# Early modulation in quarters of the channels with the latent projection between them; the gate's late modulation in the heads

## The chip, the cores and the metric

One core of one Trainium2 chip. The metric is the device time of one execution in microseconds, median of the runs shown. TensorE does the matrix products, VectorE (DVE) and ScalarE (ACT) the elementwise work, GpSimd (POOL) a little of it, and SyncE (SP) issues every load and store.

## What is computed

Two layers over 256 latent tokens (x) and 256 context tokens (ctx), width D = 2048, all float32. Layer 0 mixes tokens by latent attention, layer 1 by a Fourier mixing; each is followed by a gated convolutional feed-forward network. The part that the change touches is the start of layer 0:

```python
sh1, sc1, g1, sh2, sc2, g2 = _ada(c, ada_w[0], ada_b[0])          # silu(c) @ w + b, six vectors of 2048
csh1, csc1, ... = _ada(c_ctx, ada_w[0], ada_b[0])
hx = _rmsnorm(x, norm1_g[0]) * (1 + sc1) + sh1                      # latents
hc = _rmsnorm(ctx, norm1_g[0]) * (1 + csc1) + csh1                  # context
cq, ckv_x, kr_x = split(hx @ w_dqkv)                                # 512, 512, 64 columns
_,  ckv_c, kr_c = split(hc @ w_dqkv)
q = _rmsnorm(cq, g_q) @ w_uq                                        # 16 heads of 128 + 64 (rope)
k, v = split(_rmsnorm(ckv, g_kv) @ w_ukv)                           # 16 heads of 128 and 128, 512 keys
x = x + g1 * (softmax((q_n @ k_n + rope(q_r) @ rope(k_r)) * scale) @ v @ w_o)
```

Then `x = x + g2 * ffn(...)` with sh2 and sc2, the second layer with six vectors of its own, and a last norm.

## The kernel before

**Weights.** Every weight matrix is cut into chunks of 128x1024 float32 (512 KB). SyncE loads a chunk, ScalarE casts it to a rounded high part `w_hi` (L457), VectorE makes the low part `w_lo` by a subtraction (L687, "split"), and TensorE forms each product as three matmuls, high times high, low times high and high times low (L1134 to L1136). There are four slots for `raw`, `w_hi` and `w_lo` (RING = 4), so a chunk's cast waits until the chunk four before it has been used (`chunk_used`).

**Early stage.** The two early modulations (shift and scale of the first norm, for both streams) come in 64 chunks by a stream of their own, `early` (a ring of 8), in four groups of 16 chunks; a group is half of the channels of one of the two vectors. ScalarE casts (L489), VectorE splits (L743), and TensorE multiplies the chunk with the silu of the conditions into a bank of four rows (L1187). After a group ScalarE copies the four rows out (L497) and 16 short matmuls turn them into columns (L1175). In the first group TensorE also sums the squares of ctx and x (L1196), which ScalarE has formed in one piece for each stream ahead of the first cast; in the last two groups VectorE multiplies ctx and x by the inverse root (L762). Behind the last group VectorE adds the bias, makes `scl`, splits four weight chunks, and then forms 32 products with scale and shift (`first_pre`, L778) and 32 low parts (`first_lo`, L691), while ScalarE makes the high parts.

**Latent projection.** 18 chunks in nine tiles of 128 columns: four of `ckv` and one of the rope keys `kr`, with both streams, 16 products each; then four of `cq`, latents alone. VectorE copies each tile from its bank (L801, L806), GpSimd squares and adds it (L410 to L416), and one matmul with ones sums the squares over channels (L1155). Between the tiles VectorE does 32 modulation steps (`ada_step`, L712) for the gate G1 of block 0: a late chunk (`ada`, four slots) times silu(c), added to an accumulator. The accumulator is summed over its 128 rows by 32 one-column matmuls (`ada_sum(0)`, L1164) after the first values.

**Heads.** 16 steps, three passes of a loop over four and four more written out. In step n TensorE makes the keys and queries of head n + 1 (an odd step also the rope queries, which VectorE and ScalarE turn), then transposes the probabilities of head n against `diag`, a diagonal of inverse row sums made on VectorE (L1317 waits for `diag`, L918), then in an even step two heads' values, then scores of n + 1 (L1281 to L1286) and the output of n. VectorE begins each step with two modulation steps of block 1 (SC2), then takes the low parts `kn_lo` and `qn_lo`, `diag`, a weight split, the low parts of probabilities (`pt_lo`) and values, another split and the row maxima.

**What sets the order.** Each engine runs its own list in the order in which it is written; semaphores tie them. SyncE's list per head step is two late chunks (`follow_ada`), then two weight chunks (`follow_split`), each waiting until its slot is free. An `ada_step` and the head of VectorE's step read:

```python
                dve.wait_ge(ada_in[slot], 4 * (a - slot) + 16)
                ...
                dve.scalar_tensor_tensor(part, ada[:, slot, :], one(silu_c[:, bass.ds(k, 1), 0:1]), part,
                                         ALU.mult, ALU.add).then_inc(ada_used, 1)
...
                for e in range(2):
                    ada_step(1, n, 2 * s + e, ADA_AT[1] + 2 * n + e)
```

Behind the heads come the output projection, the feed-forward network, the Fourier layer and the second network; the change alters only counts there.

Of the kernel before, what the change touches and what calls it, by code (L numbers as in the profile page):

```python
# [22 lines left out]
P = 128  # L23
D = 2048
# [20 lines left out]
C_DQKV = 0  # L45
N_DQKV = 2 * 9
C_HEAD = C_DQKV + N_DQKV
# [16 lines left out]
MODS_EARLY = 2  # L64
HALVES = 4
N_EARLY = HALVES * KT


def backbone(nc, xT, ctxT, cond, ada_early, ada_late, ada_b, gains, lat_gains, weights, conv, consts, rope,
# [4 lines left out]
    with es:  # L74
# [9 lines left out]
        def place(name, shape, dtype=f32):  # L84
# [21 lines left out]
        sqt = place("sqt", [P, 2, SEQ])  # L106
        conv_at = cursor[0]
# [46 lines left out]
        early_rows = at("early_rows", [P, HALVES, CH], f32, phase_at)  # L154
# [38 lines left out]
        cond_in, x_in, ctx_in, small_in, conv_in, dft_in = (  # L193
            sem(n) for n in ("cond_in", "x_in", "ctx_in", "small_in", "conv_in", "dft_in"))
# [5 lines left out]
        early_hi, early_lo, early_used, rows_out, rows_turned = (  # L200
            sem(n) for n in ("early_hi", "early_lo", "early_used", "rows_out", "rows_turned"))
# [5 lines left out]
        sq0_done, xr_done = sem("sq0_done"), sem("xr_done")  # L207
        pre_done, h_hi_done, h_ready = sem("pre_done"), sem("h_hi_done"), sem("h_ready")
        lat_pre, lat_hi, lat_ready = sem("lat_pre"), sem("lat_hi"), sem("lat_ready")
        kr_rot, kr_step, kr_hi_done, kr_ready, kr_zero = (  # L210
            sem("kr_rot"), sem("kr_step"), sem("kr_hi_done"), sem("kr_ready"), sem("kr_zero"))
# [17 lines left out]
        T_UP0, T_DFT = 14, 14 + 2 * FT  # L229
# [6 lines left out]
        SQ_LAT, SQ_ADDS = 12, KT - 1  # L236
# [6 lines left out]
        def row(t, i):  # L243

            return one(t[:, bass.ds(i, 1), :])

# [19 lines left out]
        def _(sp):  # L266
# [4 lines left out]

            def follow_split(c, slot):
# [15 lines left out]
            sp.dma_start(const_s[:, :, :], consts).then_inc(small_in, 16)  # L288
# [4 lines left out]
            sp.dma_start(ctx_s[:, :, :], ctxT).then_inc(ctx_in, 16)  # L293
            sp.dma_start(x[:, :, :], xT).then_inc(x_in, 16)
            for e in range(EARLY_RING):
                sp.dma_start(early[:, e, :], ada_early[e, :, :]).then_inc(early_in[e], 16)
            with sp.Fori(1, N_EARLY // EARLY_RING) as i:
                for e in range(EARLY_RING):
                    sp.wait_ge(early_lo, EARLY_RING * (i - 1) + e + 1)
                    sp.dma_start(early[:, e, :], one(ada_early[bass.ds(EARLY_RING * i + e, 1), :, :]  # L300
                                                     .rearrange("o p n -> p o n"))).then_inc(early_in[e], 16)
            for c in range(RING):
                sp.wait_ge(early_lo, N_EARLY - EARLY_RING + c + 1)
                load_chunk(c, c)
            for s in range(RING):
                sp.wait_ge(early_lo, N_EARLY - RING + s + 1)
                sp.dma_start(ada[:, s, :], ada_late[s, :, :]).then_inc(ada_in[s], 16)
            for c in range(RING):
                follow_split(c, c % RING)

            a = 0
            for t in range(9):
                for _ in range((5, 4, 2)[(t > 3) + (t > 4)]):
                    follow_ada(a, a % RING)
                    a += 1
                for c in (2 * t + 4, 2 * t + 5):
                    follow_split(c, c % RING)

            for c in (22, 23, 24):
# [11 lines left out]
            with sp.Fori(0, 3) as i:  # L331
                heads(4 * i, None)
# [1271 lines left out]
```

## Time and profile before

| | us |
|---|---|
| median of 3 runs | 2355.03 (2353.98 to 2371.52) |
| the profiled execution | 2367.01, its span 2365.2 |
| TensorE busy | 2223.1 (94%) |
| VectorE busy | 1779.4 (75%) |
| ScalarE busy | 1117.2 (47%) |
| GpSimd busy | 180.6 (8%) |
| moved by DMA | 546.90 MB, 231 GB/s over the span |
| mean granted clock of TensorE | 0.965 |

The early stage runs to about 130 us of the profiled execution, the projection from there to the first scores at 273.46 us, the heads to 525 us. A row of a time line gives the start, the length of a run of like instructions, the engine, the line, what is written and read, the count ("x4"), and in brackets how long the engine had waited before it and for what. PEclk is the granted clock of TensorE as a share of full speed.

### The profile page before, as it was taken

The numbers are of one execution on the slowest core, as the hardware profiler recorded it, in microseconds if no ns is written. First come the engines' busy times: TensorE is split into PE (matmuls) and PEld (weight loads), VectorE is DVE, ScalarE is ACT, GpSimd is POOL, SyncE is SP. The second block draws the span as 40 slices with busy tenths as digits, with TensorE's granted clock in tenths as the row PEclk, the third lists the DMA queues.
The fourth block names the chain that finished last, engine by engine and source line by source line (L and its number), as shares of the span: only waits on it lengthen the run. The fifth ranks groups of instructions, "written<-read, shape, count | busy, mean of one in ns | idle before, by whom it ended". The sixth has DMA issues, their size and how long they took to land.

```text
span 2365.2 us, 47926 instructions
## 1 busy us (share of the span) xinstructions
PE 2223.1 (94%) x17414; PEld 2132.2 (90%) x17414; DVE 1779.4 (75%) x2221; ACT 1117.2 (47%) x1441; POOL 180.6 (8%) x152
## 2 busy tenths in 40 slices
PE   5888788989899999999999999989999999999997
PEld 3268777879899999999999998989999999999997
DVE  4999667669888888878868886988886664445665
ACT  5742344433456666633335534336666663334542
POOL 0013100004200000000000040430000000000013
PEclk9989899999899999989989999989999999999999
DMA  8957444339677888779977871867775554555553
GB/s 310 335 186 280 148 140 133 125 118 343 226 266 275 276 280 278 274 275 370 373 257 277 278 261 40 318 251 257 274 249 188 193 179 168 186 186 180 188 183 125
DMA packets 149967, 546.90 MB, mean 231 GB/s; under 512 B 17040, under 2 KB 17552, under 8 KB 149648
## 3 DMA queue, kind: packets, MB, share of 16 engines
q1 hardware_dynamic: 149904, 546.04, 66.6%
q8 instruction: 42, 0.69, 0.1%
q14 instruction: 21, 0.17, 0.0%
HBM read 543.88 MB, written 2.10 MB: 231 GB/s over the span
## 4 chain that ended last, share of the span: by engine, by line
PE 76%; DVE 12%; issue 6%; DMA 3%; ACT 2%; POOL 1%; DVEq 0%; SPq 0%; ACTq 0%; POOLq 0%
PE bank L1134 22%; PE bank L1136 22%; PE bank L1135 22%; DVE acc L712 3%; DVE w_lo L687 3%; DMA ada<-ada_late 2%; PE bank L1164 2%; PE bank L1140 2%; PE bank L1141 1%; PE bank L1142 1%; DVE w_lo L743 1%; PE bank L1187 1%; PE bank L1317 1%; PE bank L1196 1%; DMA x<-xT 1%
## 5 line engine op out<-in xcount | busy, mean ns | idle before, releaser
L457 ACT CAST w_hi<-raw 128x1024 fp32r<-128x1024 f32 x638 | 666.6, 1050 | 628.8 <-PE bank L1136 554.4
L1134 PE MATMUL bank<-h_hi,w_hi 128*128 128x256 f32 x3216 | 914.4, 284 | 22.8 <-DVE w_lo L687 17.8
L687 DVE TENSOR_TENSOR w_lo<-raw,w_hi 128x1024 fp32r<-128x1024 f32 x642 | 780.6, 1228 | 185.4 <-ACT w_hi L457 185.3
L1135 PE MATMUL bank<-h_lo,w_hi 128*128 128x256 f32 x3216 | 911.7, 283 | 0.0
L1136 PE MATMUL bank<-h_hi,w_lo 128*128 128x256 f32 x3216 | 911.3, 283 | 0.0
L1134 PEld LDWEIGHTS bank<-h_hi,w_hi 128*128 128x128 f32 x3216 | 614.8, 191 | 27.4 <-issue 24.6
L1135 PEld LDWEIGHTS bank<-h_lo,w_hi 128*128 128x128 f32 x3216 | 614.8, 191 | 0.0
L1136 PEld LDWEIGHTS bank<-h_hi,w_lo 128*128 128x128 f32 x3216 | 614.5, 191 | 0.0
L712 DVE SCALAR_TENSOR_TENSOR acc<-ada,silu_c,acc 128x1024 f32<-128x1024 f32 x320 | 428.6, 1384 | 13.8 <-issue 9.4
L1134 PE MATMUL bank<-a_hi,w_hi 128*128 128x256 f32 x1408 | 395.9, 281 | 1.7 <-DVE a_lo L691 1.7
L1136 PE MATMUL bank<-a_hi,w_lo 128*128 128x256 f32 x1408 | 396.0, 281 | 0.0
L1135 PE MATMUL bank<-a_lo,w_hi 128*128 128x256 f32 x1408 | 395.7, 281 | 0.0
L1134 PEld LDWEIGHTS bank<-a_hi,w_hi 128*128 128x128 f32 x1408 | 266.4, 189 | 2.1 <-DVE a_lo L691 2.1
L1135 PEld LDWEIGHTS bank<-a_lo,w_hi 128*128 128x128 f32 x1408 | 267.0, 190 | 0.0
L1136 PEld LDWEIGHTS bank<-a_hi,w_lo 128*128 128x128 f32 x1408 | 266.2, 189 | 0.0
L427 POOL TENSOR_TENSOR sqt<-x 128x256 f32 (+1 forms) x64 | 66.2, 1035 | 1950.5 <-DVE x L953 1950.4
L620 ACT ACTIVATE cv<-bank,conv_s 128x256 f32<-128x256 f32 x176 | 98.7, 561 | 171.3 <-PE bank L1136 171.3
L1000 DVE SCALAR_TENSOR_TENSOR cv<-bank,conv_s,cv 128x255 f32<-128x255 f32 x176 | 84.4, 480 | 71.0 <-ACT cv L620 71.0
L1003 DVE SCALAR_TENSOR_TENSOR cv<-bank,conv_s,cv 128x255 f32<-128x255 f32 x176 | 85.0, 483 | 26.3 <-DVE cv L1000 15.6
L743 DVE TENSOR_TENSOR w_lo<-early,w_hi 128x1024 fp32r<-128x1024 f32 x64 | 75.6, 1221 | 32.2 <-ACT w_hi L489 31.8
L691 DVE TENSOR_TENSOR a_lo<-ga,a_hi 128x256 f32 x88 | 37.4, 425 | 60.6 <-ACT a_hi L626 60.6
L1187 PE MATMUL bank<-w_hi,silu_s 128*4 128x512 f32 x128 | 46.2, 444 | 38.6 <-DVE w_lo L743 38.0
(185 smaller groups left out, 2436.0 us busy)
## 6 DMA issues: line engine op xcount, KB each, us to landing
raw<-weights SPq DMA_DIRECT2D x642, 512.0 KB, 4.6
ada<-ada_late SPq DMA_DIRECT2D x320, 512.0 KB, 4.9
early<-ada_early SPq DMA_DIRECT2D x64, 512.0 KB, 5.1
ctx_s<-ctxT SPq DMA_DIRECT2D x1, 2048.0 KB, 7.8
x<-xT SPq DMA_DIRECT2D x1, 2048.0 KB, 12.2
outT<-h_pre SPq DMA_DIRECT2D x4, 512.0 KB, 2.7
dft_s<-dft SPq DMA_DIRECT2D x1, 768.0 KB, 7.7
conv_s<-conv SPq DMA_DIRECT2D x2, 176.0 KB, 3.7
```

What stands on the lines that cost most here:

```text
L427: pool.tensor_tensor(sqt[:, s, :], xm, xm, ALU.mult).then_inc(sqt_done, 1)
L457: act.copy(w_hi[:, slot, :], raw[:, slot, :]).then_inc(hi_done, 1)
L620: act.activation(cv[:, s, g, :], bank[(T0 + 2 * s + g) % 4][:, 0:SEQ], ACT.Identity, bias=taps[:, :, 3], scale=taps[:, :, 1]).then_inc(mid ...
L687: dve.tensor_tensor(w_lo[:, slot, :], raw[:, slot, :], w_hi[:, slot, :].bitcast(f32), ALU.subtract)\
L712: dve.scalar_tensor_tensor(part, ada[:, slot, :], one(silu_c[:, bass.ds(k, 1), 0:1]), part, ALU.mult, ALU.add).then_inc(ada_used, 1)
L743: dve.tensor_tensor(w_lo[:, slot % RING, :], early[:, slot, :], w_hi[:, slot % RING, :].bitcast(f32), ALU.subtract).then_inc(early_lo, 1)
L1000: dve.scalar_tensor_tensor(v[:, 1:SEQ], b[:, 0:SEQ - 1], t[:, :, 0], v[:, 1:SEQ], ALU.mult, ALU.add).then_inc(left_done, 1)
L1003: dve.scalar_tensor_tensor(v[:, 0:SEQ - 1], b[:, 1:SEQ], t[:, :, 2], v[:, 0:SEQ - 1], ALU.mult, ALU.add).then_inc(tile_taken, 1)
L1134: pe.matmul(out, wh, hi_part, start=first, stop=False)
L1135: pe.matmul(out, wh, lo_part, start=False, stop=False)
L1136: return pe.matmul(out, wl, hi_part, start=False, stop=last)
L1187: mm = pe.matmul(bank[2 * (h % 3) + b][0:4, :], silu_s[:, k, :], w[:, e % RING, b * 512:(b + 1) * 512], start=(k == 0 and w is w_hi), stop ...
```

## The change

The early modulation is put in another order: a quarter is now 16 chunks with both shift and scale for a quarter of the channels. `prologue()` lists the 82 chunks of early stage and projection in one stream of weights: in quarters 2 to 4 two chunks of the latent keys and values, for the channels of the quarter before, follow the twelfth and the fourteenth early chunk; then come two chunks of rope keys, the last two of `ckv`, and eight of `cq`. Both streams of a product go into one bank of 512 columns (`both_streams`). The modulated input is formed for a quarter of the channels at a time: one fused product with scale and inverse root (`first_pre`), the high part on ScalarE with the shift as a bias (`first_hi`), the low part fused with the shift (`first_lo`), at the chunks that PRE_AT, HI_AT and LO_AT name. The loads of ctx and x stand between the first chunks, those of the small tables behind the eighth. The squares of ctx and x are formed in quarters on ScalarE between casts. The squares of the latents move from GpSimd to ScalarE, and a matmul of each of four tiles sums them (`lat_sum`); `ckv` and `cq` are normalised straight from their banks. The first values are made in two halves round the sum for the queries, and the keys ahead of the rope queries.

The gate's 32 modulation steps go from the projection to the heads: each of the 16 head steps does four, block 0 in heads 0 to 7, block 1 in heads 8 to 15. The sum of block 0, its bias and the clearing of the accumulators for block 1 stand at the start of head 8. All 16 head steps are written out, and so is GpSimd's loop over residual squares. The counts of semaphores are renumbered.

The diff, cut to its core:

```diff
+def prologue():
+    plan = []
+    for g in range(QUARTERS):
+        for k in range(KT):
+            plan.append(("ada", g, k))
+            if g and k in (11, 13):
+                plan.append(("ckv", g - 1, (k - 11) // 2))
+    plan += [("kr", 0, 0), ("kr", 0, 1), ("ckv", QUARTERS - 1, 0), ("ckv", QUARTERS - 1, 1)]
+    return plan + [("cq", t, e) for t in range(LT) for e in range(2)]
...
+        PRE_AT = {4: (0, 1), 5: (2, 3), 6: (4,), 7: (5,), 8: (6,), 9: (7,)}
+        HI_AT = {5: (0, 1), 6: (2, 3), 7: (4,), 8: (5,), 9: (6,), 10: (7,)}
+        LO_AT = {5: (0,), 6: (1, 2), 7: (3,), 8: (4,), 9: (5,), 10: (6,), 11: (7,)}
...
@@ SyncE @@
                 for s in range(4):
-                    for e in range(2):
-                        follow_ada(ADA_AT[1] + 2 * (n0 + s) + e, (2 * s + e) % RING)
+                    for e in range(4):
+                        follow_ada(4 * (n0 + s) + e, e)
                     for e in range(2):
...
@@ GpSimd @@
-            for n, (T, src, dst) in enumerate(srcs):
-                pool.wait_ge(tile_taken, T + 1)
...
-                pool.tensor_tensor(sqt[:, n % 2, :], src, src, ALU.mult).then_inc(sqt_done, 1)
...
@@ ScalarE @@
+            for c, (kind, g, k) in enumerate(PLAN):
+                split_early(c)
...
+                if kind == "ada" and g:
+                    if k == 1:
+                        rows(g - 1)
+                    for j in HI_AT.get(k, ()):
+                        first_hi(g - 1, j)
...
+                if kind == "cq" and (g, k) in ((0, 1), (1, 0)):
+                    act.wait_ge(chunk_used, C_OF["ckv", QUARTERS - 1, g] + 1)
+                    for t in (2 * g, 2 * g + 1):
+                        act.activation(acc0[:, t * NTOK:(t + 1) * NTOK], bank[t][:, :], ACT.Square).then_inc(lat_sq, 1)
...
@@ VectorE @@
+            def first_pre(g, j):
+                k, context = QK * g + j // 2, j % 2 == 0
+                dst, src, i, cols = (ctx_s, ctx_s, 1, slice(0, SEQ)) if context else (h_pre, x, 0, slice(SEQ, NTOK))
+                dve.scalar_tensor_tensor(dst[:, k, :], src[:, k, :], scl[:, i, k:k + 1], rstd[:, cols],
+                                         ALU.mult, ALU.mult).then_inc(pre_done, 1)
...
-                for _ in range((5, 4, 2)[(t > 3) + (t > 4)]):
-                    ada_step(0, a // 2, a % 4, a)
-                    a += 1
...
                 first, second = [(C_HEAD + 7 + 2 * s + e) % RING for e in range(2)]
-                for e in range(2):
-                    ada_step(1, n, 2 * s + e, ADA_AT[1] + 2 * n + e)
+                if n == HEADS // 2:
+                    mods(0)
+                    clear_accs(1)
+                for e in range(4):
+                    ada_step(2 * n // HEADS, 2 * (n % (HEADS // 2)) + e // 2, e, 4 * n + e)
...
-            with dve.Fori(0, 3) as i:
-                for s in range(4):
-                    step(4 * i + s, s, 2 * i + (s + 1) // 2, -1, None)
-            for s in range(4):
-                step(12 + s, s, 6 + (s + 1) // 2, (s > 1) + (s > 2) - 1, C_WO + 3)
+            for n in range(HEADS):
+                step(n, n % 4, (n + 1) // 2, (n > 13) + (n > 14) - 1, C_WO + 3)
...
@@ TensorE @@
+            def both_streams(out, slot, u, k):
+                product(out[:, 0:SEQ], slot, u, hc_hi[:, k, :], hc_lo[:, k, :], k == 0, False)
+                return product(out[:, SEQ:NTOK], slot, u, h_hi[:, k, :], h_lo[:, k, :], False, k == KT - 1)
...
-            def norm_sum(cols, need):
-                pe.wait_ge(sq_done, need)
-                pe.matmul(bank[6][:, 0:cols], ones, sq[:, 0:cols], start=True, stop=True)\
-                    .then_inc(norm_summed, 1)
+            def lat_sum(squares, cols, need):
+                pe.wait_ge(lat_sq, need)
+                for t in range(LT):
+                    mm = pe.matmul(bank[6][:, 0:cols], ones, squares[:, t, :], start=(t == 0), stop=(t == LT - 1))
+                mm.then_inc(norm_summed, 1)
...
             pe.wait_ge(lat_ready, LT)
-            values(0, C_HEAD % RING, C_HEAD, 0)
-            ada_sum(0)
+            values(0, C_HEAD % RING, C_HEAD, 0, (0,))
+            lat_sum(cq_sq, SEQ, 2 * LT)
+            values(0, C_HEAD % RING, C_HEAD, 0, (1,))
+            keys((C_HEAD + 2) % RING, C_HEAD + 2, 2)
             pe.wait_ge(lat_ready, 2 * LT)
             rope_queries((C_HEAD + 1) % RING, C_HEAD + 1, 2)
-            keys_queries((C_HEAD + 2) % RING, C_HEAD + 2, 2, 0)
+            queries((C_HEAD + 2) % RING, 0)
...
+                if n == HEADS // 2:
+                    ada_sum(0)
                 if last < 1:
-                    keys_queries(slots[odd], c + odd, q if odd else q - 2, q - 2 if odd else q - 1)
+                    keys(slots[odd], c + odd, q if odd else q - 2)
+                    queries(slots[odd], q - 2 if odd else q - 1)
```

How it moves instructions:

VectorE, the first pass of the head loop, in the kernel before (`acc_58` is the accumulator of the late modulation; 2 steps of block 1 stand here; `raw` holds weight chunks):

```order
L712 SCALAR_TENSOR_TENSOR acc_58<-ada,silu_c,acc_58 128x1024 x2
L859 ISA
L691 TENSOR_TENSOR kn_lo<-bank,kn_hi 128x512
L861 REGISTER_ALU
L691 TENSOR_TENSOR qn_lo<-bank,qn_hi 128x256
L914 REGISTER_ALU
L915 RECIPROCAL rinv<-psum_row 128x2
L918 TENSOR_SCALAR diag<-const_s,rinv 128x128 x2
```

and the same head step in the changed kernel, where it is no longer in a loop:

```order
L745 SCALAR_TENSOR_TENSOR acc_58<-ada,silu_c,acc_58 128x1024 x4
L724 TENSOR_TENSOR kn_lo<-bank,kn_hi 128x512
L724 TENSOR_TENSOR qn_lo<-bank,qn_hi 128x256
L969 RECIPROCAL rinv<-psum_row 128x2
L972 TENSOR_SCALAR diag<-const_s,rinv 128x128 x2
L720 TENSOR_TENSOR w_lo<-raw,w_hi 128x1024
```

Four modulation steps (of block 0 here) now stand where two stood, ahead of the low parts of the keys and queries and of `diag`.

VectorE in the early stage of the kernel before, the body of the loop over the last two quarters' worth of chunks:

```order
L743 TENSOR_TENSOR w_lo<-early,w_hi 128x1024
L762 ISA
L762 TENSOR_TENSOR ctx_s<-ctx_s,rstd 128x256
L762 ISA
L762 TENSOR_TENSOR h_pre<-x,rstd 128x256
L742 REGISTER_ALU
L743 TENSOR_TENSOR w_lo<-early,w_hi 128x1024
```

and in the changed kernel from the fourth chunk of a quarter on:

```order
L790 TENSOR_TENSOR mod_c<-bank,bias_s 128x2x4
L791 TENSOR_TENSOR mod<-bank,bias_s 128x2x4
L794 SCALAR_TENSOR_TENSOR scl<-mod_c,gain_s 128x4
L794 SCALAR_TENSOR_TENSOR scl<-mod,gain_s 128x4
L777 TENSOR_TENSOR w_lo<-early,w_hi 128x1024
L802 SCALAR_TENSOR_TENSOR ctx_s<-ctx_s,scl,rstd 128x256
L802 SCALAR_TENSOR_TENSOR h_pre<-x,scl,rstd 128x256
L777 TENSOR_TENSOR w_lo<-early,w_hi 128x1024
L802 SCALAR_TENSOR_TENSOR ctx_s<-ctx_s,scl,rstd 128x256
L802 SCALAR_TENSOR_TENSOR h_pre<-x,scl,rstd 128x256
L810 SCALAR_TENSOR_TENSOR hc_lo<-ctx_s,mod_c,hc_hi 128x256
```

The modulation of the quarter before, its products and its low parts (`hc_lo`, `h_lo`) now stand between the splits of the running quarter; before, all of them stood behind the last early split.

## Rows read from the trace of the kernel before

**Rows 1.** The page: the chain's shares by engine (part 4); the late loads (part 6).

```profile
PE 76%; DVE 12%; issue 6%; DMA 3%; ACT 2%; POOL 1%; DVEq 0%; SPq 0%; ACTq 0%; POOLq 0%
...
ada<-ada_late SPq DMA_DIRECT2D x320, 512.0 KB, 4.9
```

**Rows 2.** Stretches: us, busy PE, PEld, DVE, ACT, POOL (x), PEclk, DMA, GB/s.

```profile
0.00:54.80 54.80, 30.13 (x128) 18.23 (x128) 20.80 (x21) 28.59 (x26) 0.20 (x4) 1.00 0.83 318
129.60:160.80 31.20, 23.51 (x126) 19.48 (x127) 27.97 (x74) 18.75 (x39) 0.00 (x0) 0.78 0.26 89
163.00:200.00 37.00, 37.00 (x316) 37.00 (x315) 35.70 (x30) 6.32 (x6) 19.16 (x15) 1.00 0.92 320
283.50:525.00 241.50, 211.30 (x1417) 191.00 (x1417) 166.37 (x290) 98.06 (x188) 0.00 (x0) 0.99 0.40 131
```

**Rows 3.** Chain, early stage: start, length, engine, result, line, instructions.

```profile
25.53 0.92 PE bank L1187 x4
...
60.40 1.87 PE bank L1175 x16
```

**Rows 4.** TensorE in time order, second quarter's start (start, length, what it waited for).

```profile
54.82 0.63 PE L1187 MATMUL bank<-w_hi,silu_s 128*4 128x512 f32 x2 [2.48 <-DVE w_lo L743]
```

**Rows 5.** VectorE in time order, third quarter: two splits.

```profile
87.69 2.35 DVE L743 TENSOR_TENSOR w_lo<-early,w_hi 128x1024 fp32r<-128x1024 f32 x2
```

**Rows 6.** VectorE in time order, a later normalisation: three fused products.

```profile
633.23 1.27 DVE L979 SCALAR_TENSOR_TENSOR h_pre<-x,scl,rstd 128x256 f32<-128x256 f32 x3
```

**Rows 7.** ScalarE in time order, end of the third quarter.

```profile
101.86 1.05 ACT L497 COPY early_rows<-bank 4x512 f32<-4x512 f32 x2 [4.82 <-PE bank L1187]
102.81 3.88 ACT L489 CAST w_hi<-early 128x1024 fp32r<-128x1024 f32 x4
```

**Rows 8.** VectorE in time order, latent projection: copies of tiles, gate's steps.

```profile
160.78 0.76 DVE L801 COPY ckv<-bank 128x256 f32<-128x256 f32 x2
...
204.35 0.75 DVE L801 COPY kro<-bank 128x256 f32<-128x256 f32 x2
205.01 4.87 DVE L712 SCALAR_TENSOR_TENSOR acc<-ada,silu_c,acc 128x1024 f32<-128x1024 f32 x4
```

**Rows 9.** Chain, end of the projection: the gate's sum, the first scores.

```profile
257.04 3.48 PE bank L1164 x32
...
273.46 0.47 PE bank L1281
```

**Rows 10.** TensorE in time order: sum of squares of the query latents.

```profile
248.11 1.20 PE L1155 MATMUL bank<-sq,const_s 128*128 128x256 f32 x2 [7.22 <-POOL sq L416]
```

**Rows 11.** VectorE in time order: an even and an odd head step.

```profile
310.88 2.47 DVE L712 SCALAR_TENSOR_TENSOR acc<-ada,silu_c,acc 128x1024 f32<-128x1024 f32 x2
...
314.37 0.42 DVE L691 TENSOR_TENSOR qn_lo<-bank,qn_hi 128x256 fp32r<-128x256 f32 x1 [0.42 <-ACT qn_hi L538]
314.90 0.48 DVE L918 TENSOR_SCALAR diag<-const_s,rinv 128x128 f32<-128x128 f32 x2
...
328.93 2.48 DVE L712 SCALAR_TENSOR_TENSOR acc<-ada,silu_c,acc 128x1024 f32<-128x1024 f32 x2
...
333.92 0.48 DVE L918 TENSOR_SCALAR diag<-const_s,rinv 128x128 f32<-128x128 f32 x2
...
336.77 0.42 DVE L691 TENSOR_TENSOR qr_lo<-tq,qr_hi 128x256 fp32r<-128x256 f32 x1
```

**Rows 12.** Waits of TensorE in the heads: us, count, longest.

```profile
PE bank L1317 <- DVE diag L918: 23.0, 16, 3.9
```

**Rows 13.** Stretches round two idle times of TensorE (columns as in rows 2).

```profile
232.64:234.98 2.34, 0.01 (x2) 0.03 (x1) 2.34 (x3) 1.04 (x1) 2.34 (x1) 1.00 0.56 184
234.98:240.00 5.02, 5.02 (x42) 5.02 (x43) 4.93 (x5) 0.34 (x1) 3.78 (x4) 1.00 0.92 322
270.48:273.46 2.98, 0.00 (x1) 0.03 (x1) 2.29 (x6) 2.02 (x3) 0.00 (x0) 1.00 0.00 0
274.70:277.70 3.00, 3.00 (x9) 2.35 (x8) 2.61 (x3) 0.27 (x1) 0.00 (x0) 0.50 0.57 175
```

More of the change, by code:

```diff
@@ L329, in heads @@
                             follow_split(C_HEAD + 7 + 2 * (n0 + s) + e, (C_HEAD + 7 + 2 * s + e) % RING)
-            with sp.Fori(0, 3) as i:
-                heads(4 * i, None)
-            heads(12, C_WO + 3)
+            for n0 in range(0, HEADS, 4):
+                heads(n0, C_WO + 3)
             sp.wait_ge(t_done, 2 * HEADS)
@@ L520, in _, with cq_square @@
                     act.copy(kr_hi[ROPE:P, 1, :], kro[ROPE:P, :]).then_inc(kr_hi_done, 1)
+                if kind == "cq" and (g, k) == (2, 1):
+                    std(2, NTOK)
+            def cq_square(t):
+                act.wait_ge(chunk_used, C_OF["cq", t, 1] + 1)
+                act.activation(cq_sq[:, t, :], cq_bank(t), ACT.Square).then_inc(lat_sq, 1)
+            cq_square(0)
+            cq_square(1)
+            for m in range(LT):
+                act.wait_ge(lat_pre, m + 1)
+                act.copy(ckv_hi[:, m, :], ckv[:, m, :]).then_inc(lat_hi, 1)
+            split(C_HEAD, C_HEAD)
+            split(C_HEAD + 1, C_HEAD + 1)
+            cq_square(2)
+            split(C_HEAD + 2, C_HEAD + 2)
+            split(C_HEAD + 3, C_HEAD + 3)
+            cq_square(3)
             std(3, SEQ)
@@ L839, in _ @@
+            for m in range(LT):
+                dve.wait_ge(lat_hi, m + 1)
+                lo_of(ckv_lo[:, m, :], ckv[:, m, :], ckv_hi[:, m, :], lat_ready)
+            for c in range(C_HEAD, C_HEAD + RING):
+                split(c, c % RING)
             dve.wait_ge(norm_summed, NRM_Q + 1)
@@ L937, in step @@
                 lo_of(row(h_lo, n), bank[3][:, 0:SEQ], row(h_hi, n), o_taken)
[L939 to L943 removed]
+            for n in range(HEADS):
+                step(n, n % 4, (n + 1) // 2, (n > 13) + (n > 14) - 1, C_WO + 3)
             mods(1)
@@ new lines, in rope_keys, with latent_q @@
+            def rope_keys(c, half):
+                pe.wait_ge(lo_done, c + 1)
+                for u in range(8):
+                    k = 8 * half + u
+                    if k == 4:
+                        turn(QUARTERS - 1)
+                    if k >= KT - QK:
+                        pe.wait_ge(h_ready, 2 * (k + 1))
+                    mm = both_streams(bank[6][:, :], c % RING, u, k)
+                mm.then_inc(chunk_used, 1)
+            def latent_q(c, t, half):
+                pe.wait_ge(lo_done, c + 1)
+                for u in range(8):
+                    k = 8 * half + u
+                    mm = product(cq_bank(t), c % RING, u, h_hi[:, k, :], h_lo[:, k, :], k == 0, k == KT - 1)
+                mm.then_inc(chunk_used, 1)
@@ L1332, in step @@
                 mm.then_inc(o_done, 1)
-            with pe.Fori(0, 3) as i:
-                for s in range(4):
-                    step(4 * i + s, s, 2 * i + (s + 1) // 2, -1)
-            for s in range(4):
-                step(12 + s, s, 6 + (s + 1) // 2, (s > 1) + (s > 2) - 1)
+            for n in range(HEADS):
+                step(n, n % 4, (n + 1) // 2, (n > 13) + (n > 14) - 1)
             ada_sum(1)
```

538 lines of the change are left out of this document (263 added, 275 removed).

## The prediction

> **What bounds the kernel now.** I read the windows by stage first, then the waits of TensorE, then time lines of VectorE at the places that the change touches. The chain that ended last is three quarters TensorE work [rows 1], so a stage shrinks only where TensorE waits. It waits in two of the stages that the change touches. From 129.6 to 160.8 us, between the last early chunk and the first latent tile, it is busy for 23.5 of 31.2 us and much of that at half clock (0.78 granted), while VectorE makes the modulation, four splits and 64 small operations in a row [rows 2]. In the heads it is busy for 211.3 of 241.5 us, and 23.0 us of the rest are 16 waits for `diag` of VectorE [rows 2, 12]. In the middle of the latent projection it does not wait: 37.00 of 37.00 us [rows 2], although VectorE does the gate's modulation steps there.
>
> **The quarters.** Beside the 18 latent chunks the plan has the same 64 early chunks, and per quarter (2 to 4) 16 early and two latent ones. Prices: early chunk on TensorE 0.92, turn of the rows 1.87 [rows 3]; split on VectorE 2.35/2 = 1.17 [rows 5]; the fused product or low part of a 256-wide tile 0.40, from three in 1.27 with the first at 0.48 [rows 6]; cast 3.88/4 = 0.97, alone 1.05, and the two row copies 1.05 [rows 7]. A chunk of both streams is half a tile of before: four tiles from 160.78 to 204.35 us make 43.57/8 = 5.45 [rows 8].
> With four weight slots, chunk c + 4 cannot be cast before chunk c is used. So a quarter is three stretches in line. Start: after the second latent chunk, TensorE still has two early chunks (1.84), then come the row copies (1.05), a cast (0.97), two splits (2.34) and the four small modulation operations (about 0.6, an estimate): 6.9 us with the gaps, to the fifth chunk's split. Then VectorE paces: nine splits (10.5) and 16 fused operations (6.4), 16.9 us, in which TensorE has eight chunks of 0.92 and is idle for half the time. Then TensorE paces: 5.45 + 2 x 0.92 + 5.45 = 12.7 us, VectorE held by the slots. Sum 36.5 us. Loads are hidden: 18 chunks of 0.52 MB in 36.5 us are 259 GB/s, and the first stage moved 318 at a share of 0.83 [rows 2].
> The first quarter I leave as it was: the second begins at 54.8 us [rows 4]. `x` lands behind four chunks, 2.1 MB less 0.46 MB of small tables, 5 us later at 318 GB/s, but the squares no longer stand ahead of the first cast. I allow 4 us either way. To the fifth split are 5.7 us more (split, chunk, turn, modulation, the clock after the wait), 60.5. Ends of the quarters: 60.5 + 16.9 + 12.7 = 90.1, then 126.6 and 163.1 us.
> Rest of the projection: two early chunks, two key chunks, turn: 1.84 + 10.9 + 1.87 + 0.4 = 15.0; the last latent pair 10.9; four query tiles of one stream 4 x 5.45 = 21.8; the sum of squares is now four matmuls of 512 columns where it was one, by the 1.20 us of one of 256 at half clock [rows 10] 2.4 each, half of that at full clock, so 4.8 to 9.6; I take 4.8: 163.1 + 52.5 = 215.6. From the last query tile to the first scores there are now 273.46 - (248.11 - 7.22) = 32.6 us [rows 9, 10]. Of it go the 7.2 us for GpSimd's squares, which ScalarE does now beside the tiles, and the gate's sum, 3.48 [rows 9]: 21.9 stay. First scores at 237.5 instead of 273.5: **36 us gained**. Below: if quarters do not split into stretches and TensorE's own 16 x 0.92 + 1.87 + 10.9 = 27.5 us set them, 27 us more. Above: if half clock at each latent pair costs 1.7 us, 5 us less.
>
> **The moved modulation steps.** In the projection they were covered by TensorE, so taking them away there gives nothing of its own. In the heads each step of VectorE gets four at its start in place of two, 4.87 instead of 2.47 us [rows 8, 11]. Queued behind them are `kn_lo`, `qn_lo` and `diag`, for which the transposes wait. In an even step `qn_lo` has 0.42 us of waiting that a later start covers [rows 11]: +2.4 - 0.5 = +1.9. In an odd step VectorE has no idle time from 328.93 to `qr_lo` at 336.77 [rows 11], and the scores wait for that: +2.4. Eight of each: **+34.4**. The loads follow: four of 4.9 us [rows 1] after each use, a step ahead of the next, hidden; without that cover up to 4.9 us a step. In SP's queue they stand ahead of the two weight loads of the step as two did.
> At head 8 the gate's sum (3.48) now stands ahead of the keys on TensorE, and VectorE waits for it, adds the bias, clears the accumulator and only then starts its four steps: +5.5. Twelve heads come out of a loop, which saves some register operations: -1.
> **The clock.** TensorE's waits for `diag` are 23.0/16 = 1.4 us now [rows 12]; they become about 3.2 (even) and 3.7 us (odd). An idle time of 2.34 us kept the clock at 1.00; one of 2.98 us was followed by 0.50 for 3.00 us [rows 13]. Half clock over 3.0 us of work costs 1.5 us. In an even step TensorE is busy from the transposes on, so all of it counts; in an odd one it waits for `qr_lo` anyhow, and I take 0.5. Sum 8 x 2.0 = **+16**; the bounds are nothing (the clock holds) and 16 x 1.5 + 3 = 27.
> The Trainium skill, "TensorE: Matmul & The Clock Gate", section "Why this matters for your kernels", asks for no idle gaps above about 3 us between bursts of matmuls. The trace agrees as far as it goes, with the drop at 2.98 us. By that bound the even steps are so near that they might stay at full clock, and the sum would be 12 us less, about 2362; by the rows they drop, and I go by the rows.
> Sum: -36 + 34.4 + 5.5 - 1 + 16 = **+19 us**. The profiled execution took 2367.0, so 2386; on the median of 2355.0, which lies 12 below it, **2374 us**. Everything after the heads is unchanged.
>
> **Rivals.**
> 1. Forecast: the heads give back more than the projection gains, with the clock. 2374, own range 2362 to 2388. Chance 0.45.
> 2. The clock holds in the heads: for it, no drop in the heads so far with waits of 1.4 us; against it, the 2.98 us. -16: 2358. Chance 0.19.
> 3. Slower by clearly more: each of the 16 waits costs its full 1.5 us and a second drop comes at each latent pair, since TensorE is half idle in the VectorE-paced stretches before them: +8 + 5 and 3 for head 8, 2390. It decides if half clock is seen in the quarters at all. Chance 0.16.
> 4. Quarters overlap: VectorE's stretch hides behind the latent chunks, 27.5 us each. For it, no engine's own work in a quarter is over 28 us; against it, the four slots. -27: 2347. Chance 0.12.
> 5. Faster: the moved steps cost nothing, because VectorE is busy for only 166 of 241 us in the heads [rows 2]. Against it, the wait for `diag` in all 16 steps [rows 12]. Without 34 and the 16 of clock: 2324. It decides if TensorE's wait for `diag` stays under 2 us. Chance 0.08.
>
> **Numbers.** A measurement of this kernel can tell about 1% (24 us) from no change. Cases 2 and 4, and of the first what lies below 2379, are within it: 0.19 + 0.12 + 0.27 = 0.58. Slower by more: 0.18 of the first and the third, 0.34. Faster: case 5, 0.08. The range leaves out case 5 and the far half of 3 and 4: 2345 to 2393.
>
> **What would show it.** First scores near 237 us and ends of the quarters 36 to 37 us apart would confirm the projection; 28 apart is case 4. In the heads the wait for `diag` should be over 3 us and the mean granted clock well under 0.99; a clock of 0.99 is case 2, waits as before case 5. A pair of heads should take 4.3 us more by the steps and 2 by the clock. Wrong beyond these cases would be a wait for loads of modulation chunks in the heads, or a stall where the unrolled steps begin.

## The result, and the profile after

The changed kernel takes 2380.29 us (median; 2378.23 to 2382.62), the kernel before 2359.48 (2353.98 to 2371.52). The ratio is 1.0076, 95% interval 1.0053 to 1.0099: 12 to 23 us slower, where +19 had been forecast. The forecast time was 2374; of the 6 us between, 4.5 are the median of the kernel before, which has one more run here than in the prediction. Both halves of the forecast's sum are there too: the first scores come early, and the heads give more than that back.

Busy time, the granted clock in 40 slices and the shares of the chain, from the page of the changed kernel:

```profile
PE 2227.1 (94%) x17426; PEld 2134.3 (90%) x17426; DVE 1759.1 (74%) x2189; ACT 1120.2 (47%) x1455; POOL 149.4 (6%) x128
...
PEclk9999999989899999989989999989999999999999
...
PE 78%; DVE 13%; issue 5%; ACT 2%; DMA 2%; DVEq 0%; POOL 0%; SPq 0%; ACTq 0%; POOLq 0%
```

The busy sums hardly differ from those of before; what moved are waits. The chain of the changed kernel names the end of each quarter, the two early chunks behind its second latent chunk (start, length):

```profile
90.02 1.87 PE bank L1250 x8
...
126.87 1.87 PE bank L1250 x8
...
163.72 1.85 PE bank L1250 x8
```

Busy time by stretch, columns as in [rows 2]: three quarters, and the heads from the first scores to the last full step:

```profile
58.60:92.40 33.80, 28.03 (x159) 16.25 (x159) 25.19 (x36) 17.82 (x24) 0.00 (x0) 0.95 0.78 266
92.40:129.20 36.80, 31.12 (x176) 18.05 (x176) 27.45 (x39) 22.13 (x29) 0.00 (x0) 0.95 0.78 257
129.20:166.10 36.90, 31.20 (x181) 18.86 (x182) 27.56 (x39) 22.23 (x30) 0.00 (x0) 0.95 0.78 257
241.78:515.00 273.22, 221.87 (x1398) 199.12 (x1398) 199.25 (x313) 95.56 (x183) 0.00 (x0) 0.96 0.48 165
```

The second and third of these quarters take 36.85 us from end to end. In the heads the clock is 0.96, where it was 0.99 [rows 2]. TensorE in time order shows why (length, then in brackets how long it waited, and for whom):

```profile
241.78 0.76 PE L1366 MATMUL bank<-kn_hi,qn_lo 128*128 128x512 f32 x1 [4.06 <-DVE qr_lo L724]
...
253.23 2.05 PE L1405 MATMUL bank<-diag,prob 128*128 128x128 f32 x16 [2.98 <-DVE diag L972]
...
271.86 0.70 PE L1355 MATMUL bank<-qraw,rope_s 128*128 128x256 f32 x2 [1.48 <-DVE qraw L918]
274.32 2.05 PE L1405 MATMUL bank<-diag,prob 128*128 128x128 f32 x16 [1.76 <-DVE diag L972]
277.38 0.50 PE L1366 MATMUL bank<-kn_hi,qn_lo 128*128 128x512 f32 x1 [1.01 <-DVE qr_lo L724]
...
289.00 3.68 PE L1405 MATMUL bank<-diag,prob 128*128 128x128 f32 x16 [3.07 <-DVE diag L972]
...
326.41 3.58 PE L1405 MATMUL bank<-diag,prob 128*128 128x128 f32 x16 [3.07 <-DVE diag L972]
...
363.99 3.61 PE L1405 MATMUL bank<-diag,prob 128*128 128x128 f32 x16 [3.07 <-DVE diag L972]
...
406.50 2.05 PE L1405 MATMUL bank<-diag,prob 128*128 128x128 f32 x16 [2.77 <-DVE diag L972]
...
538.13 3.63 PE L1216 MATMUL bank<-const_s,acc 128*128 128x1 f32 x32
```

The 16 transposes of an even step take 2.05 us at full clock and about 3.6 where the clock was halved, which is so in six of the eight even steps and in none of the odd ones ahead of the last. The first scores stand at 241.78 us instead of 273.46 [rows 9]: 31.7 us gained. The sum behind the heads ends at 541.76; before it began at 523.07:

```profile
523.07 3.63 PE L1164 MATMUL bank<-const_s,acc 128*128 128x1 f32 x32
```

So the heads take 300.0 us where they took 253.2, 46.7 us more. That makes +15.0 up to here; behind it the changed kernel's span is 3.9 us the shorter of the two, in stages that were not changed and by less than runs of the kernel before differ among themselves.

VectorE's list in the changed kernel, an odd step and the start of an even one:

```profile
341.59 4.86 DVE L745 SCALAR_TENSOR_TENSOR acc<-ada,silu_c,acc 128x1024 f32<-128x1024 f32 x4
346.37 0.42 DVE L918 COPY qraw<-bank 128x256 f32<-128x256 f32 x1
...
348.96 0.48 DVE L972 TENSOR_SCALAR diag<-const_s,rinv 128x128 f32<-128x128 f32 x2
...
357.74 4.86 DVE L745 SCALAR_TENSOR_TENSOR acc<-ada,silu_c,acc 128x1024 f32<-128x1024 f32 x4
...
363.65 0.48 DVE L972 TENSOR_SCALAR diag<-const_s,rinv 128x128 f32<-128x128 f32 x2
```

Four steps, 4.86 us in all, stand between a step's start and all that TensorE waits for in it.

### The profile page after: what moved, and what is told of

It is laid out like the page before. It is cut to its first block, busy times and chain, and to the rows that moved or that the text cites. A ratio compares the mean times of both kernels' runs of the same rounds, so it can differ in the third digit from the quotient of the medians.

```text
span 2376.4 us, 46892 instructions
## 1 busy us (share of the span) xinstructions
PE 2227.1 (94%) x17426; PEld 2134.3 (90%) x17426; DVE 1759.1 (74%) x2189; ACT 1120.2 (47%) x1455; POOL 149.4 (6%) x128
## 4 chain that ended last, share of the span: by engine, by line
PE 78%; DVE 13%; issue 5%; ACT 2%; DMA 2%; DVEq 0%; POOL 0%; SPq 0%; ACTq 0%; POOLq 0%
PE bank L1185 23%; PE bank L1186 22%; PE bank L1187 22%; DVE acc L745 4%; DVE w_lo L720 2%; PE bank L1216 2%; DVE w_lo L777 2%; PE bank L1191 1%; PE bank L1192 1%; PE bank L1193 1%; PE bank L1405 1%; DMA ada<-ada_late 1%; PE bank L1250 1%; ACT prob L584 1%; DMA early<-weights 1%
## 5 line engine op out<-in xcount | busy, mean ns | idle before, releaser
L467 ACT CAST w_hi<-raw 128x1024 fp32r<-128x1024 f32 x624 | 651.9, 1049 | 585.4 <-PE bank L1187 537.9
L720 DVE TENSOR_TENSOR w_lo<-raw,w_hi 128x1024 fp32r<-128x1024 f32 x624 | 757.7, 1226 | 185.8 <-ACT w_hi L467 185.7
L745 DVE SCALAR_TENSOR_TENSOR acc<-ada,silu_c,acc 128x1024 f32<-128x1024 f32 x320 | 420.1, 1361 | 9.4 <-issue 7.0
L437 POOL TENSOR_TENSOR sqt<-x 128x256 f32<-128x256 f32 x64 | 66.8, 1044 | 2209.2 <-DVE x L1004 2209.2
L777 DVE TENSOR_TENSOR w_lo<-early,w_hi 128x1024 fp32r<-128x1024 f32 x80 | 95.8, 1219 | 52.7 <-ACT w_hi L487 52.4
L487 ACT CAST w_hi<-early 128x1024 fp32r<-128x1024 f32 x80 | 80.6, 1040 | 51.7 <-PE bank L1187 31.7
L1405 PE MATMUL bank<-diag,prob 128*128 128x128 f32 x256 | 43.3, 339 | 42.8 <-DVE diag L972 42.8
```

Of the source, the lines that this page charges most:

```text
L467: act.copy(w_hi[:, slot, :], raw[:, slot, :]).then_inc(hi_done, 1)
L487: act.copy(w_hi[:, c % RING, :], source(c)).then_inc(hi_done, 1)
L720: dve.tensor_tensor(w_lo[:, slot, :], raw[:, slot, :], w_hi[:, slot, :].bitcast(f32), ALU.subtract)\
L777: dve.tensor_tensor(w_lo[:, c % RING, :], source(c), w_hi[:, c % RING, :].bitcast(f32), ALU.subtract)\
L1405: mm = pe.matmul(bank[6 + qt][:, t * P:(t + 1) * P], prob[:, qt, t * P:(t + 1) * P], diag[:, qt, :], start=True, stop=True)
```

## The experiments

Ratios are to runs of the kernel before on the same chip, whose medians were 2362 to 2364 us; the changed kernel itself stands at 1.0076. The runs are from four chips, so runs on different ones compare by these ratios.

| run | us | ratio, 95% interval |
|---|---|---|
| e1_thin | 2341.25 | 0.9892 (0.9865 to 0.9919) |
| e2_move_alone | 2399.81 | 1.0136 (1.0105 to 1.0166) |
| e3_break_wait | 2381.05 | 1.0070 (1.0048 to 1.0092) |
| e9_fill | 2373.42 | 1.0047 (1.0028 to 1.0066) |
| e10_fill_both | 2371.66 | 1.0037 (1.0020 to 1.0053) |
| e4_diag_first | 2352.63 | 0.9942 (0.9920 to 0.9963) |
| e8_before_diag_first | 2348.42 | 0.9931 (0.9906 to 0.9956) |
| e5_later_latents | 2372.35 | 1.0034 (1.0020 to 1.0047) |
| e6_spread | 2326.63 | 0.9847 (0.9831 to 0.9864) |
| e11_spread_before | 2343.78 | 0.9919 (0.9892 to 0.9945) |
| e7_spread_later | 2317.36 | 0.9806 (0.9789 to 0.9822) |
| e7_again | 2314.36 | 0.9789 (0.9765 to 0.9812) |

### Are the four steps the loss in the heads?

```diff
-                part = acc[:, (e % 2) * CH:(e % 2 + 1) * CH]
+                n = 1 if thin else CH
+                part = acc[:, (e % 2) * CH:(e % 2) * CH + n]
...
-                    ada_step(2 * n // HEADS, 2 * (n % (HEADS // 2)) + e // 2, e, 4 * n + e)
+                    ada_step(2 * n // HEADS, 2 * (n % (HEADS // 2)) + e // 2, e, 4 * n + e, e > 1)
```

> The changed kernel with two of the four modulation steps of every head working on one column in place of 1024 (part of the gate and of the scale is left out; loads, waits and order stay). Theory (the steps at the start of VectorE's head step make the loss in the heads): a pair of heads falls from 37.6 us to about 32, the granted clock in the heads from 0.96 back to 0.99, the time by 8 x 3.9 + 10 less about 3 for the short steps, 38 us, to about 2342. Rival (the heads written out, or four loads ahead of the two weight loads, make it): the pair stays above 35 us and the time above 2365.

Measured 2341.25. TensorE in time order in e1_thin:

```profile
251.33 2.05 PE L1406 MATMUL bank<-diag,prob 128*128 128x128 f32 x16 [1.32 <-DVE diag L973]
270.54 2.05 PE L1406 MATMUL bank<-diag,prob 128*128 128x128 f32 x16 [1.44 <-DVE diag L973]
283.47 2.05 PE L1406 MATMUL bank<-diag,prob 128*128 128x128 f32 x16 [1.31 <-DVE diag L973]
```

A pair is back at 32.1 us, at full clock but for the last step (as in the kernel before), with the waits of before. Writing out the heads and the order of the loads cost at most the 0.2 us a pair that are left over the 31.9 of before: the length of the moved steps is the loss.

### What did the steps cost where they stood?

```diff
@@ VectorE, projection @@
-                for _ in range((5, 4, 2)[(t > 3) + (t > 4)]):
-                    ada_step(0, a // 2, a % 4, a)
...
@@ VectorE, head step @@
-                for e in range(2):
-                    ada_step(1, n, 2 * s + e, ADA_AT[1] + 2 * n + e)
+                for e in range(4):
+                    ada_step(2 * n // HEADS, 2 * (n % (HEADS // 2)) + e // 2, e, 4 * n + e)
```

> The kernel before with one part of the change alone: the gate's 32 modulation steps go from the projection to the heads, four in each head step, heads written out, sum of the gate at head 8. Theory (in the projection they were covered by TensorE): first scores come no more than 5 us earlier (and 3.5 for the gate's sum), the heads take 47 us more, the time is about 2400, 1.017 of before. Rival (they were not covered): the projection shrinks by up to 32 x 1.2 = 38 us and the time stays near 2368.

Measured 2399.81, as expected, but by other parts than expected, and it is luck that they cancel: the first scores stand at 257.79 us, 15.7 earlier, not 8.5 at most, and the heads take 55 us more than before, not 47. TensorE's waits in the query tiles, first in the kernel before, then in e2_move_alone:

```profile
224.14 0.55 PE L1134 MATMUL bank<-h_hi,w_hi 128*128 128x256 f32 x1 [6.63 <-DVE w_lo L687]
234.98 0.36 PE L1134 MATMUL bank<-h_hi,w_hi 128*128 128x256 f32 x1 [2.33 <-DVE w_lo L687]
```

```profile
220.87 0.45 PE L1122 MATMUL bank<-h_hi,w_hi 128*128 128x256 f32 x1 [3.06 <-DVE w_lo L680]
229.48 0.36 PE L1122 MATMUL bank<-h_hi,w_hi 128*128 128x256 f32 x1 [1.18 <-DVE w_lo L680]
239.85 1.19 PE L1143 MATMUL bank<-sq,const_s 128*128 128x256 f32 x2 [4.46 <-POOL sq L412]
```

In the middle of the projection the steps were covered: TensorE's first wait begins at 217.5 us before and at 217.8 in e2_move_alone. At the query tiles, two steps to each, VectorE was behind with its splits and TensorE waited; without them its waits for `w_lo` fall by 3.57 and 1.15 us, and that for the squares from 7.22 [rows 10] to 4.46. So the sum of squares starts 8.3 us earlier. From there to the first scores it is 17.9 us, before it was 25.4 (248.11 to 273.46 [rows 9, 10]). Gone from there are the gate's sum (3.6 us) and TensorE's wait of 1.0 us behind it, for VectorE, which had waited for the sum. Most of the rest is the clock. Behind the sum the products for the first keys and queries ran at half clock, without it they run at full clock and take 5.9 us where they took 8.4 (a stretch of 3 us of each, first in the kernel before, then in e2_move_alone):

```profile
264.00:267.00 3.00, 3.00 (x9) 2.42 (x9) 1.65 (x2) 1.05 (x1) 0.00 (x0) 0.50 0.56 175
```

```profile
250.00:253.00 3.00, 3.00 (x14) 2.49 (x15) 2.69 (x3) 1.03 (x2) 0.00 (x0) 1.00 0.25 55
```

8.3 and 7.4 are the 15.7. The heads of this run take 308 us, more than the 300 of the changed kernel, with half clock in most steps.

### What halves the clock?

Three edits leave VectorE alone and give TensorE something in its wait: a short matmul that needs `kn_lo`, in even steps (e3); two matmuls of 512 columns there (e9); these and one ahead of each of the two waits of an odd step (e10).

```diff
@@ e3 @@
+                if not odd and last < 1:
+                    pe.wait_ge(proj_taken, 4 * n + 7)
+                    pe.matmul(bank[6][:, 0:P], ident, ident, start=True, stop=True)
@@ e9 @@
+                if not odd and last < 1:
+                    for _ in range(2):
+                        pe.matmul(bank[6][:, :], ident, rope_s[:, 0:2 * SEQ], start=True, stop=True)
```

> The changed kernel with one more 128x128 matmul in each even head step, which waits for kn_lo and so cuts TensorE's wait of 3.07 us for diag into about 2.2 and 0.7 us; VectorE's list is the same. Theory (an unbroken wait of about 3 us brings half clock, as the rotation keeps it away in the odd steps): the 16 transposes of even steps take 2.05 us in place of 3.6, pairs take 35.8 in place of 37.6 us, the time falls by about 6 x 1.8 = 11 us to 2369. Rival (a short matmul does not count): transposes still take 3.6 us and the time stays at 2380.

> The changed kernel with two more matmuls of 512 columns on constants ahead of the wait for diag in every even head step (about 1 us each by the sum of squares of 512 columns, on a bank that is free there), so that TensorE has work in most of its 3.07 us of waiting; VectorE's list is the same. Theory (TensorE's idle time ahead of the transposes is what costs half clock): even transposes take 2.05 us in place of 3.5, pairs 35.8 in place of 37.6 us, the time falls by about 11 us from 2380. Rival (the clock falls for another reason): transposes stay at 3.5 us, time at 2380 or above.

> The changed kernel with matmuls of 512 columns on constants in the waits of both kinds of head step: two ahead of the wait for diag in an even step, one ahead of the rotation and one ahead of the wait for diag in an odd step (about 1 us each at full clock, less than each wait); VectorE's list is the same. Theory (filling the even steps alone left half clock in most odd steps, because TensorE's idle time there, 1.48 + 1.76 + 1.01 us in pieces, is enough for it): with both filled every set of transposes takes 2.05 us, pairs take 35.8 us, time 2368. Rival (half clock moves on to some other place in the heads or stays in the odd steps): odd transposes stay near 3 us in half of the pairs, time above 2372.

e3 gave nothing: 2381.05. Its expectation falls; the rows of TensorE round the second pair show the cut wait, and half clock in the even and now also in the odd step (in all, in five of the eight even and five of the seven odd ones):

```profile
289.62 0.77 PE L1404 MATMUL bank<-const_s 128*128 128x128 f32 x2 [2.34 <-DVE kn_lo L724]
290.35 3.34 PE L1408 MATMUL bank<-diag,prob 128*128 128x128 f32 x16
...
312.73 3.04 PE L1408 MATMUL bank<-diag,prob 128*128 128x128 f32 x16 [1.76 <-DVE diag L972]
```

e9 holds the clock in even steps and loses it in five of the seven odd ones, which wait no longer than in the changed kernel; its time, 2373.42, is lower by less than the 11 us expected:

```profile
292.23 2.05 PE L1408 MATMUL bank<-diag,prob 128*128 128x128 f32 x16 [1.35 <-DVE diag L972]
313.50 3.78 PE L1408 MATMUL bank<-diag,prob 128*128 128x128 f32 x16 [1.76 <-DVE diag L972]
```

e10 holds it in both, but for head 8 (2.61 us of waiting, then 3.56 us for the transposes); its heads, by stretch and in time order:

```profile
241.78:515.00 273.22, 240.63 (x1464) 201.76 (x1465) 204.74 (x325) 97.35 (x184) 0.00 (x0) 0.99 0.50 171
```

```profile
328.16 2.05 PE L1413 MATMUL bank<-diag,prob 128*128 128x128 f32 x16 [1.36 <-DVE diag L972]
...
364.13 2.05 PE L1413 MATMUL bank<-diag,prob 128*128 128x128 f32 x16 [1.36 <-DVE diag L972]
```

A pair takes 35.97 us where the changed kernel takes 37.6, and the time is 0.4% lower, some 9 us (the intervals of the two ratios just meet; in the traces the heads are 7.6 us shorter). So idle TensorE ahead of the transposes is the cause of half clock there and some 9 us its price. The length of one wait is not the measure: 2.34 us brought half clock in e3 and kept full clock at 234.98 us of the kernel before; 2.98 us brought it at 273.46 [rows 13] and not at 253.23 in the changed kernel; 2.61 us brought it at head 8 of e10 and 2.77 us did not at head 8 of the changed kernel (406.50). The Trainium skill, "TensorE: Matmul & The Clock Gate", section "Why this matters for your kernels", warns of idle gaps above about 3 us. By that e3 should have kept full clock; it did not, so the measurement decides against reading the rule as a bound on single gaps. Which steps are hit when the idle time comes in pieces stays open.

### Is it the number of steps or their place?

In e4 the inverse row sums and `diag` stand ahead of the four steps; in e8 ahead of the two steps of the kernel before. e6 has `diag` first and puts the eight steps of a pair where VectorE waited: five in the even step (ahead of each low part of the probabilities and of the values, and of the output's), three in the odd one (ahead of the first low part of the probabilities, between the maxima, ahead of the output's).

```diff
@@ e4, e6 and e8, start of VectorE's head step (taken out behind kq_lo_parts) @@
+                dve.wait_ge(exp_done, 2 * n + 2)
+                dve.reciprocal(rinv[:, :], psum_row[:, :]).then_inc(rinv_done, 1)
...
@@ e6, one of the places of late_step() @@
                 for qt in range(2):
+                    if not odd or qt == 0:
+                        late_step()
                     dve.wait_ge(pt_hi_done, 2 * n + qt + 1)
```

> The changed kernel with the inverse row sums and diag ahead of the four modulation steps in VectorE's head step. Theory (the steps cost time only because diag stands behind them): TensorE's waits for diag (42.8 us) and the half clock go, the odd steps keep their waits for qraw and qr_lo, the time falls by 35 to 45 us to about 2340. Rival (VectorE's list itself is the bound, so the wait turns up at the scores for kn_lo or at the output for pt_lo): the time stays above 2370.

> The kernel before with the inverse row sums and diag ahead of the two modulation steps, nothing else. Theory (diag's place, not the steps' number, makes TensorE wait): even steps lose their wait of 1.31 us, odd ones turn 1.25 us of it into a later qr_lo as in the changed kernel, so a pair takes 30.5 in place of 31.9 us, the time falls by about 11 us to 2350. Rival (two steps are short enough that the order makes no difference): time within 4 us of before.

> The changed kernel with diag first in VectorE's head step and the eight modulation steps of a pair put where VectorE waits for others: five in the even step (one before each low part of the probabilities and of the values, one before the low part of the output), three in the odd one behind the rope queries; the loads in the same order. Theory (the steps cost time by their place, not by their number): waits for diag and for qraw are gone, the odd one for qr_lo is back to 1 us, a pair falls from 37.6 to about 29.5 us, the time to about 2320. Rival (VectorE's busy time of 27 us a pair is the bound): pairs stay above 33 us, the time above 2345.

e4 took 2352.63, 12 us above its theory. Waits of TensorE in its heads (total, times, longest), and the heads as a stretch:

```profile
PE bank L1367 <- DVE qr_lo L724: 20.2, 8, 4.0
PE bank L1356 <- DVE qraw L918: 14.6, 7, 2.1
...
241.00:500.00 259.00, 224.99 (x1446) 203.46 (x1447) 206.06 (x331) 98.91 (x190) 0.00 (x0) 0.95 0.53 183
```

The waits for `diag` (42.8 us over the heads of the changed kernel) and the half clock of the even steps are gone, a pair takes 34.0 us. In the odd step nothing was won: with `diag` early TensorE waits longer for `qraw` (2.08 for 1.48 us) and `qr_lo` (2.44 for 1.01 us), which still stand behind the four steps. Nor is the clock back: it is 0.95 over the heads, and half clock now falls on the scores of five of the seven odd steps, behind the wait for `qr_lo` (0.73 from 341.75 to 345.00 us). My 35 to 45 us had counted the odd steps' 1.76 us and all of the clock as won. e8 shows the same order in the kernel before (2348.42, as expected). The order of `diag` was worth 14 us there without any other change.

e6 came to 2326.63, close to the 2320 expected. Waits of TensorE in its heads, and its busy time:

```profile
PE bank L1389 <- DVE qr_lo L729: 15.0, 8, 4.0
...
PE bank L1428 <- DVE diag L972: 4.2, 1, 4.2
```

```profile
241.00:480.00 239.00, 216.28 (x1445) 197.54 (x1446) 209.66 (x338) 99.62 (x192) 0.00 (x0) 0.98 0.63 201
```

A pair takes 29.25 us, less than the 31.9 of the kernel before, and the 30.9 of e8, with half as many steps. VectorE is busy for 88% of the heads and still not their bound; TensorE waits 1.57 us a pair, for `qr_lo`.

### What are the quarters worth, and what bounds them?

e5 puts the two latent chunks a quarter later, beside VectorE's splits; e11 is e2 with the spread of e6, so e6 without the quarters; e7 is e6 with e5.

```diff
-            if g and k in (11, 13):
-                plan.append(("ckv", g - 1, (k - 11) // 2))
+            if g > 1 and k in (4, 8):
+                plan.append(("ckv", g - 2, (k - 4) // 4))
+    plan += [("ckv", QUARTERS - 2, 0), ("ckv", QUARTERS - 2, 1)]
     plan += [("kr", 0, 0), ("kr", 0, 1), ("ckv", QUARTERS - 1, 0), ("ckv", QUARTERS - 1, 1)]
```

> The changed kernel with the two latent chunks of a quarter's channels one quarter later and at the fifth and ninth early chunk in place of the twelfth and fourteenth, so that they lie beside VectorE's splits and fused operations. Theory (a quarter is three stretches in line because VectorE's stretch and the latent chunks don't overlap): quarters of 36.9 us become about 30, the second quarter has no latent chunks and takes 27, two chunks go behind the last quarter (10.9): 58.6 + 27 + 60 + 10.9 = 156 in place of 166, the time falls by 10 us. Rival (VectorE's own 27.5 us and the waits for the four rows set a quarter wherever the chunks stand): quarters stay above 34 us, time at 2380 or, with the chunks behind them, 10 above.

> The kernel before with the gate's steps moved to the heads and spread there as in e6_spread, diag first, but without the quarters: early stage and projection are those of before less the modulation steps. It measures what the quarters are worth once the heads are the same. Theory (moving the steps brings the first scores 15.7 us earlier by itself, so the quarters bring the other 16 of the 31.7 us): first scores at 258 us, pairs of heads of 29.3 us, time 16 us above e6_spread, about 2343. Rival (the quarters bring all of it, 30 us): about 2357.

> Both of the edits above together: modulation steps of the heads in VectorE's idle places with diag first, and the latent chunks a quarter later. Theory: the two gains add, 60 + 10 us, to about 2310. Rival (one hides the other, or later latents give nothing): as the spread alone.

> The kernel of e7_spread_later once more, beside e11_spread_before on one chip: 2317 us, 25 us less than the run beside it.

TensorE in e5, at two quarters' row copies, and at the first scores:

```profile
83.06 0.40 PE L1251 MATMUL bank<-w_hi,silu_s 128*4 128x512 f32 x1 [0.22 <-ACT early_rows L501]
...
114.32 0.40 PE L1251 MATMUL bank<-w_hi,silu_s 128*4 128x512 f32 x1 [0.22 <-ACT early_rows L501]
...
232.87 0.77 PE L1367 MATMUL bank<-kn_hi,qn_lo 128*128 128x512 f32 x1 [4.03 <-DVE qr_lo L725]
```

A quarter falls from 36.85 to 31.26 us and the first scores come 8.9 us earlier; the time is 2372.35, 8 us less. So the three stretches in line were a matter of order, not a bound. e11 took 2343.78, 17 us above e6, with the first scores 16.2 us later (261.03 for 244.86): the quarters bring 16 us of the 31.7, the moved steps the other half. That is the share of the quarters once the steps are moved; the quarters without the moved steps were not run. Such figures are good to some 3 us: with the same list up to there, the first scores came at 241.31 us in e4 and at 244.86 in e6. e7, both edits, took 2317.36, 9 us under e6 on the same chip though 7 above its theory, and in a second run 2314.36, 29 us under e11 on its chip: 2% faster than the kernel before, 63 us faster than the changed kernel.

## Why the prediction was right, step by step

**The quarters: right.** Ends forecast at 90.1, 126.6 and 163.1 us, measured 90.02, 126.87 and 163.72; 36.5 us each, measured 36.85. The three stretches are there too: in the third quarter 6.7, 16.7 and 13.5 us, forecast 6.9, 16.9 and 12.7 (the four small operations, put at 0.6 us, take 0.5). The four slots show in ScalarE's list, where three casts wait for the last product of the quarter's first latent chunk:

```profile
119.43 2.95 ACT L487 CAST w_hi<-early 128x1024 fp32r<-128x1024 f32 x3 [5.33 <-PE bank L1187]
```

e5 shows that the stretches overlap in another order. That the ends agree to 0.6 us is partly luck: in e10, with the same list, the third stands at 166.69. The sign named for rival 3, half clock in the quarters, is there as well (0.56 granted from 104.50 to 108.40 us), but in VectorE's stretch, where TensorE waits anyhow; the latent pair behind it runs at 1.00.

**The rest of the projection: a price was too small.** The first scores were forecast at 237.5 and came at 241.78. A chunk of 5.45 us was worked out from 160.78 to 204.35 [rows 8], but the copy at 160.78 was itself late, behind the clearing of the accumulator. The stretch in [rows 2] gives 37.00/316 = 0.117 us a matmul, 5.6 for the 48 of a chunk; the changed kernel's last three query tiles take 17.4, or 5.8 each. Eight such chunks (two of the rope keys, the last two of `ckv`, and four query tiles) make 2 to 3 of the 4.3 us.

**"Taking them away there gives nothing of its own": wrong.** e2 gained 15.7 us before any head. The row that was read, 37.00 of 37.00 us busy, ends at 200; the steps at the query tiles lie behind it. The time came out near all the same, because the new projection was built up from TensorE's pace, with no wait at the query tiles, and held that gain under another name; that is luck and not foresight. Some 12 us of what I credited to the quarters and the squares come with the steps alone (15.7 less the 3.48 credited to the gate's sum, which is itself worth more for the clock behind it).

**The steps in the heads: right.** Forecast 4.3 us a pair; at full clock 35.97 (e10) less 31.9, 4.1, or 3.9 by the changed kernel's own first pair (253.23 to 289.00, 35.77). The wait for `diag` was to be about 3.2 us in an even and 3.7 in an odd step: the even one is 3.07, the odd one 1.76, with the rest of it at `qraw` and `qr_lo`. Head 8 was to cost 5.5 and cost 4.9 (42.5 less 37.6, from 363.99 to 406.50).

**The clock: right in kind, too large.** Forecast 16 us, by 1.5 in each even and 0.5 in each odd step; measured some 9 by e10. Six even steps lose 1.6 to 1.8 us each (pairs of 37.4 to 37.6 us beside 35.77), those of the first pair and of head 8 nothing; the odd ones lose nothing here, where rotation and scores cut their 4.25 us of waiting into 1.48, 1.76 and 1.01, though e9 shows that they can.

**The sum.** -36 + 34.4 + 5.5 - 1 + 16 = +19 was forecast; -31.7 + 46.7 = +15.0 was measured to the end of the heads in the two profiled executions. The errors, 4.3 us in the projection and 8 in the heads, have opposite signs, so the sum is nearer than its terms, and that is luck. No run shows the -1 for the loop by itself; the pair of e1, with the heads written out, is no shorter than that of before. Rival 5, the moved steps for nothing, fails on their place and not on VectorE's busy time: at the steps' start the heads take 47 us more. With `diag` first and the steps spread, the move costs nothing on balance (e11, ratio 0.9919, beside e8 with the gate's steps in the projection, 0.9931): the heads of e11 take 247 us and those of e8 241, and the first scores come 13 us earlier. e11 also spreads the two steps a head that e8 leaves at the start; those two spread alone were not run.

## What to carry to other kernels

Work that is moved onto an engine with idle time is free only at the places where that engine waits; at the start of a step it delays all that others wait for, whatever the busy share says. Look for the one result that another engine waits for and is itself ready early (here `diag`), and issue it first. When a stretch shows an engine fully busy, check that it covers the whole of what is claimed for it.

## What was not expected of the hardware

Half clock does not follow from the length of a single wait: in e9 odd steps with waits of 1.48, 1.76 and 1.01 us fell to it once the even steps no longer did, and in the changed kernel the same waits kept full clock. Filling TensorE's waits with matmuls on constants kept 0.99 and made the kernel some 9 us faster although it does more work.

Half clock can also come without a wait: at head 8 of the changed kernel the gate's sum, 32 matmuls of one column, keeps TensorE busy at 1.00, and the work right behind it runs at 0.50 (columns as in [rows 2]):

```profile
394.24:397.87 3.63, 3.63 (x35) 3.63 (x34) 0.42 (x1) 0.72 (x3) 0.00 (x0) 1.00 0.00 0
...
399.00:401.00 2.00, 2.00 (x6) 1.55 (x5) 1.97 (x2) 0.00 (x0) 0.00 (x0) 0.50 0.03 8
```
